# Decoder layer on eight cores: six own units instead of four ahead of the delta stage, four of them scaled in the projection stage

## The edit

Six own units (z of heads 0 to 5) are computed at the end of the projection stage instead of four, and four of them are scaled by VectorE in that stage instead of two; the two others are read first thing in the delta stage. Units 4 and 5 take the first bank again, so TensorE waits until units 0 and 1 have been read from it. `delta_order` leaves out the first six units, and has 58 units of filler instead of 60 in the same places, 16 quarters ahead of the first chunk's products as before. Three weight blocks are reloaded in the projection stage, as before.

```diff
-AHEAD_UNITS, RELOADED, SCALED = 4, 3, 2
+AHEAD_UNITS, RELOADED, SCALED = 6, 3, 4
...
     def half(self, use):
-        return self.two[use // 2][:, 256 * (use % 2):256 * (use % 2) + 256]
+        return self.two[use // 2 % 2][:, 256 * (use % 2):256 * (use % 2) + 256]
...
             for m in range(AHEAD_UNITS):
                 pe.wait_ge(late.loaded[m], 16)
+                if m >= 4:
+                    pe.wait_ge(flow.d_free, m // 2 * 2 - 2)
                 for k in range(KC):
...
-        banks_of, last_on, lent = [("n", None)] * 2 + [("d", None)] * 2, {"n": [0, 1], "d": [2, 3]}, True
+        banks_of, last_on, lent = [("n", None)] * 2 + [("d", None)] * 2 + [("n", 1)] * 2, {"n": [0, 1, 4, 5], "d": [2, 3]}, True
```

## The program it belongs to

```python
x = x + 0.5 * swiglu(rmsnorm(x, n_f1), f1_g, f1_u, f1_d)
h = rmsnorm(x, n_mix)
proj = h @ w_in
sc_b, sc_c, sc_x, qkv_pre, a_raw, b_raw, z, gate_a, gate_b = split_columns(proj)
conv_out, sc_buf = causal_dwconv(sc_c * sc_x, sc_buf, sc_w)
y_a = sc_b * conv_out
y_b, gdn_buf, gdn_s = gdn_mixer(qkv_pre, a_raw, b_raw, z, gdn_buf, gdn_s, gc_w,
                                a_log, dt_bias, norm_g, segments)
merged = jax.nn.sigmoid(gate_a) * (y_a @ w_a) + jax.nn.sigmoid(gate_b) * (y_b @ w_b)
x = x + merged @ w_o
x = x + 0.5 * swiglu(rmsnorm(x, n_f2), f2_g, f2_u, f2_d)
```

## Where the time went without the edit

| what | value |
|---|---|
| three timings | 1448.93, 1469.2, 1573.66 us (median 1469.2) |
| profiled execution, its own time | 1446.29 us |
| its span (slowest core; all cores 1436.4 to 1444.5) | 1444.5 us |
| TensorE busy, share of the span | 1378.0 us, 95% |
| VectorE / ScalarE / GpSimd busy | 852.6 / 519.1 / 574.1 us |
| granted TensorE clock, 950 to 1000 us | 1.00 |
| granted TensorE clock, 1000 to 1050 us | 0.93 |
| granted TensorE clock, 1050 to 1100 us | 0.97 |

### Its profile

One profiled execution on the slowest core, in us unless ns is written; L12 is line 12 of the kernel. 1 busy time (PEld: TensorE's weight loads), 2 busy tenths in 40 slices (PEclk: granted clock), 3 DMA queues, 4 the chain that ended last, 5 costly groups with the idle time before them and its releaser, 6 DMA issues. The chain is left out here.

```text
span 1444.5 us, 25372 instructions; the slowest of 8 cores (1436.4 to 1444.5 us)
## 1 busy us (share of the span) xinstructions
PE 1378.0 (95%) x10003; PEld 1335.6 (92%) x10003; DVE 852.6 (59%) x1617; ACT 519.1 (36%) x941; POOL 574.1 (40%) x509
## 2 busy tenths in 40 slices
PE   3999999999999999999989999998999999999997
PEld 3999999999999999999989898998889978999997
DVE  7864765748476675847576767774766653332211
ACT  5524333333334333343474766411242135212001
POOL 1245665656566565657445222087420012000000
PEclk9999999999999999999999999999999999999999
DMA  7001101111110111111210343474856652489980
GB/s 211 16 30 59 59 30 59 59 45 44 59 59 30 59 45 44 59 59 40 77 49 15 98 101 98 103 221 149 253 155 191 201 149 84 132 268 330 330 284 16
DMA packets 95925, 157.88 MB, mean 109 GB/s; under 512 B 25536, under 2 KB 62784, under 8 KB 95808
## 3 DMA queue, kind: packets, MB, share of 16 engines
q1 hardware_dynamic: 95808, 156.26, 34.5%
HBM read 140.64 MB, written 15.59 MB: 108 GB/s over the span
## 5 line engine op out<-in xcount | busy, mean ns | idle before, releaser
L503 POOL TENSOR_TENSOR ffn_w_lo<-g_w_raw,ffn_w_hi 128x512 fp32r<-128x512 f32 x217 | 289.3, 1343 | 245.8 <-ACT ffn_w_hi L883 242.4
L754 PE MATMUL ffn_bank<-ffn_h,ffn_w_hi 128*128 128x396 f32 x592 | 203.0, 343 | 0.0
L753 PE MATMUL ffn_bank<-ffn_h,ffn_w_hi 128*128 128x396 f32 x592 | 202.3, 342 | 0.1
L755 PE MATMUL ffn_bank<-ffn_h,ffn_w_lo 128*128 128x396 f32 x592 | 202.4, 342 | 0.0
L883 ACT ACTIVATE ffn_w_hi<-g_w_raw 128x512 fp32r<-128x512 f32 x217 | 134.1, 628 | 152.1 <-PE ffn_bank L755 49.4
L1137 DVE SCALAR_TENSOR_TENSOR g_x<-ffn_bank,g_x 128x396 f32<-128x396 f32 (+1 forms) x372 | 170.3, 526 | 8.8 <-PE ffn_bank L202 6.6
L2526 PE MATMUL two_bank<-own_h,late_late_raw 128*128 128x136 f32 (+2 forms) x832 | 123.2, 295 | 7.5 <-DVE dlt_gate L2676 7.2
L200 PE MATMUL prj_bank<-prj_h,prj_w_hi 128*128 128x396 f32 (+1 forms) x384 | 127.0, 331 | 0.8 <-DVE prj_h L1711 0.8
L201 PE MATMUL prj_bank<-prj_h,prj_w_hi 128*128 128x396 f32 (+1 forms) x384 | 124.3, 324 | 0.0
L202 PE MATMUL prj_bank<-prj_h,prj_w_lo 128*128 128x396 f32 (+1 forms) x384 | 124.0, 323 | 0.0
L2526 PEld LDWEIGHTS two_bank<-own_h,late_late_raw 128*128 128x128 f32 x832 | 108.2, 195 | 10.9 <-issue 8.4
(11 more groups left out here) (343 smaller groups left out, 3091.0 us busy)
## 6 DMA issues: line engine op xcount, KB each, us to landing
late_late_raw<-in_w_in SPq DMA_DIRECT2D x56, 512.0 KB, 4.6
g_w_raw<-in_ffn_w_gate SPq DMA_DIRECT2D x22, 512.0 KB, 4.7
g_w_raw<-in_ffn_w_down SPq DMA_DIRECT2D x22, 512.0 KB, 4.4
g_w_raw<-in_ffn_w_up SPq DMA_DIRECT2D x21, 512.0 KB, 4.4
g_w_raw<-in_w_in SPq DMA_DIRECT2D x17, 512.0 KB, 5.6
scratch_kv<-prj_out SPq DMA_DIRECT2D x16, 528.0 KB, 3.0
fin_w_ring<-in_ffn_w_gate SPq DMA_DIRECT2D x16, 512.0 KB, 19.2
fin_w_ring<-in_ffn_w_up SPq DMA_DIRECT2D x16, 512.0 KB, 19.7
```

The source lines that it names most:

```text
L503: pool.tensor_tensor(lo, self.source(g, pair, name), hi.bitcast(F32), ALU.subtract).then_inc(self.lo_done, 1)
L753: pe.matmul(out, w_hi[:, kc, :], hi, start=first and kc == 0, stop=False, skip_group_check=True)
L754: pe.matmul(out, w_hi[:, kc, :], lo, start=False, stop=False, skip_group_check=True)
L755: mm = pe.matmul(out, w_lo[:, kc, :], hi, start=False, stop=kc == KC // 2 - 1, skip_group_check=True)
```

## Measured

Slower: a run takes 0.61% more time than it did.

The changed kernel is slower: its median is 1453.14 us (lowest 1448.18), that of the kernel before, run beside it, 1448.26 us (lowest 1443.14). Over all executions the medians are 4.9 us apart. In some executions, whatever the kernel, two cores of a die or all four are granted a lower clock; the ratio leaves out most of these, and the means by die further down leave out every die with a core whose mean granted clock is 0.98 or less. The ratio is 1.0061 with a 95% interval from 1.0038 to 1.0083, some 9 us. It still holds times of 1469.55 and 1469.70 us; the times under 1460 us have means of 1452.0 (14) and 1445.3 us (12), 6.7 us apart. So the loss is some 7 to 9 us.

The account below looks back on a forecast made before the run. TensorE, busy for 95% of the span, was taken as the bound; -3.8 - 0.5 + 2 = -2.3 us, and from 1446.29 us (profiled) and 1448.93 us (lowest timing) it expected 1446 us, range 1441 to 1468.

Parts of the forecast that it names:

- Step 1: End of projection stage: two more units fit into TensorE's 6.42 us gap before GpSimd ends, -3.8 us.
- Step 2: End of delta stage: filler of 3.94 us behind the last norm sums goes, leaving a new wait, +2 us.
- Step 3: Start of delta stage: weight ring, five blocks ahead instead of seven, runs dry; 3 to 6 us slower, outside the sum.
- early units that outlast GpSimd: End of projection stage: units run past GpSimd's end; 3 to 6 us slower, about 1453 us, outside the sum.
- Step 4: First 64 products behind the hand-over: shorter gap returns up to 2.6 us of clock loss, counted as -0.5 us.

## Review

### Why the prediction was wrong

**The outcome and its cause.** The prediction was a gain of 2.3 us; the kernel became slower by 0.6% (0.4 to 0.8%), some 7 to 9 us. The cause is not that two units run in the projection stage. It is that `delta_order` then has the same 16 quarters of filler ahead of the first chunk and hands out all later filler two units too early. With six units ahead but the order of before restored from the first chunk on (8 quarters there instead of 16), the slowest core of a die took 1441.4 us on average, the kernel before beside it 1441.9. With only four units ahead but the order of the change, it took 1448.6 us against 1443.7 for the kernel before beside it, and the ratio to the kernel before was 1.0042 (1.0007 to 1.0078); the changed kernel, measured apart, has 1448.7. The loss has three parts, which are named below in turn: a bare end of the delta stage, waits for weight blocks, and a fall of TensorE's clock.

**Step 1, the gap at the hand-over: wrong, and the first step that failed.** The prediction read from the timeline of core 0 that GpSimd closes the projection stage 4.6 us after TensorE's last early unit, so that two more units would fit in for nothing (-3.8 us). In that execution this core was the exception. The seven other cores of the same execution looked like core 3, in the kernel before:

```profile
991.32 7.57 PE L1619 MATMUL two_bank<-own_h,late_late_raw 128*128 128x136 f32 x64
...
997.91 0.30 POOL L251 TENSOR_TENSOR flow_sys_x<-flow_sys_x,flow_outer 128x60 f32<-128x60 f32 x1
...
1000.56 7.65 PE L2526 MATMUL two_bank<-own_h,late_late_raw 128*128 128x136 f32 x64 [1.66 <-DVE dlt_gate L2676]
```

GpSimd ends at 998.2, TensorE at 998.9: TensorE closes the stage itself, and the 1.66 us are the hand-over, to which the profile counts VectorE's first read of the delta stage. Two units more lengthen the stage by 3.7 us (9.84 to 13.54 on the mean core) and shorten the delta stage by as much. So there is no saving on a core like this one. There is one where GpSimd is late, and such cores are not rare: in the kernel before with only the filler order changed, five of eight cores had a gap of 2.8 to 6.5 us there. But the two units ahead with the order of before brought 0.5 us on the slowest core of a die (1441.4 against 1441.9, with standard errors of 0.9 and 0.5), where the sum had 3.8.

GpSimd is late where its last steps run beside VectorE's convolution. Core 0 of the kernel before, where they do, and core 3, where they are over by then:

```profile
990.86 4.02 DVE L1787 SCALAR_TENSOR_TENSOR prj_conv<-prj_pre,g_tables,prj_conv 128x1051 f32<-128x1051 f32 x3
992.40 1.30 POOL L251 TENSOR_TENSOR flow_sys_x<-flow_sys_x,flow_outer 128x60 f32<-128x60 f32 x1
```

```profile
991.22 0.32 POOL L251 TENSOR_TENSOR flow_sys_x<-flow_sys_x,flow_outer 128x60 f32<-128x60 f32 x1
993.02 4.02 DVE L1787 SCALAR_TENSOR_TENSOR prj_conv<-prj_pre,g_tables,prj_conv 128x1051 f32<-128x1051 f32 x3
```

The same subtraction takes 1.30 us in the one place and 0.32 in the other, and the substitution ends 3.1 us later on core 0 (995.3 against 992.2), though the steps up to 989.6 and 989.9 us had kept pace. That the one slows the other is read from this overlap and was not tried apart.

**Step 2, the end of the delta stage: the mechanism right, the size too small.** It said that the filler behind the last norm sums, 32 products of 3.94 us, would be gone, and counted 2 us for the bare wait. The gap grew from 0.86 to 3.12 us (2.3 us, as said), but behind it the 128 products of the final stage took 17.3 us instead of 15.06 on the mean core, since the granted clock falls to 0.50 in the gap or within 1.3 us behind it, for 3.4 or 6.8 us: together 4.5 us. This was the term that was too small, by 2.5 us. With two units of filler held back for the end, both numbers returned to 0.9 and 15.06 us on every core, and the mean core gained 2.6 us.

**Step 3, the weight blocks: named only as the way in which it could go wrong.** The prediction gave this, or early units that outlast GpSimd, as the way to a slower kernel, 3 to 6 us or about 1453 us, and left it out of the sum. The median of 1453.14 us agrees by luck: the measured loss is 7 to 9 us, and the saving of step 1 that did not come, the end and the clock have their share in it. Six of the eight cores waited 0.4 to 4.5 us for a weight block. TensorE on core 3 of the changed kernel, at unit 11:

```profile
1019.08 2.05 PE L2379 MATMUL dlt_a_bank<-dlt_state,dlt_k_g 128*128 128x128 f32 x16
1024.71 3.87 PE L2528 MATMUL two_bank<-own_h,late_late_raw 128*128 128x156 f32 x16 [3.59 <-DMA late_late_raw<-in_w_in]
```

And the requests for transfers of the same core, at the start of the delta stage (start, time over which they were issued, last the count):

```profile
1009.09 4.51 SPq L2272 DMA_DIRECT2D dlt_x_inv_g<-scratch_x  x8
...
1014.59 7.57 SPq L213 DMA_DIRECT2D late_late_raw<-in_w_in  x7
1022.20 0.70 SPq L2259 DMA_DIRECT2D dlt_k_g<-scratch_kv  x1
```

Where the stage begins only five blocks are in the ring or on their way instead of seven, and the next ones are requested behind the operands of the first chunk, at 1014.6 us; TensorE wants one at 1021.1. In the kernel before the same request goes out at 1011.5 (core 3) and two units more stand before it. The block asked for at 1014.59 landed 10.1 us later, at 1024.67, and 1.3 us behind the 512 KB of the sample state (`dlt_sample_state`), which had been asked for just before it. With the blocks of three units cut to 64 KB the slowest core of a die was 4.7 us faster (1444.0 against 1448.7), but three cores still waited 2.2 to 3.2 us, for the first of these small blocks, which on core 0 landed 8.4 us after its request and 0.2 us behind the sample state. With two of the blocks asked for in the projection stage at full size, and two units of filler held back for the end, no core waited. The Trainium skill, "DMA: Bandwidth & Descriptors", section "Queues, rings and completion order", states that each DMA engine consumes the descriptors of a ring in their order; by that rule a block's transfer begins behind what was asked for before it, and the traces agree with the 1.3 and 0.2 us. The prediction had the count, five blocks ahead instead of seven, but put no wait for it into the sum.

**Step 4, the clock: the sign wrong.** It counted 0.5 us of clock as regained. The kernel before lost little by the clock on seven of its eight cores, 0 or 1.7 us, and 5.1 on core 0 (one minus the granted clock, summed over 990 to 1300 us). The changed one lost 3.4 to 11.9 us there. One part comes with the longer waits: at the end on all cores, behind the wait for a block on three, behind a long hand-over on two. Another stands around 1050 us, where TensorE pauses for 1.2 us in a stretch with little work, and where some cores fall to half clock for 10.2 or 13.7 us. A fall of 13.7 us costs 6.2 us, as measured between two cores of one die in one execution, both without a wait for a block (263.82 against 257.64 us from the first chunk to the final stage). In the changed kernel three of eight cores fell so, with four units ahead and the new order seven. Over the six profiled executions with the new order it was two to seven of eight each, over the two with the old order (the kernel before, and six units ahead with the order of before) none of sixteen. So it goes with the order of the filler; which products of it bring the fall about, and what decides on one core, was not tried and stays open. The Trainium skill, "TensorE: Matmul & The Clock Gate", section "Part 1: The HAM clock gate", has the gate pass half or all of the pulses, by how busy TensorE has been, and says that one kernel runs a different number of slow products from run to run; the trace agrees, with 0.50 and 1.00 on two cores at the same products.

**What was gained, and not predicted.** The new order cuts the waits on the recurrent state from 5.5 to 3.1 us on every core; what in the order does it was not tried. With two units of filler held back for the end and the blocks of three units loaded to an eighth, the mean core took 1436.2 us, 4.4 under the kernel before (1440.6). On a core with hardly a block wait (0 or 0.7 us) and no fall near 1050 us the changed kernel is already a little faster: cores 0, 4 and 6 need 447.3 to 447.7 us from the first early unit to the end, the seven cores of the kernel before with a short hand-over 447.4 to 449.5. But the metric is the slowest of eight, and the block waits and the fall hit some of them: the mean core lost 1.3 us (1441.9 against 1440.6), the slowest of a die 5.0 (1448.7 against 1443.7), and the slowest of all eight 7 to 9.

### What to carry to other kernels

Before a gap is filled, look at it on every core and in more than one execution: here the gap of 6.42 us was on the slowest core alone and 1.7 us on the seven others, and in another execution with the same projection stage five cores had 2.8 to 6.5 us. Work that is taken off the front of a list of filler shifts all that is behind it; the count of filler at the start, the reserve for the end and the depth of the ring of loads have to move with it, or the gain turns into waits at places far from the edit. Where the slowest core counts, a wait that comes on some cores costs more than its mean: with three weight blocks cut to an eighth the mean core gained 1.8 us and the slowest of a die 4.7. Even a block of 64 KB landed only behind the 512 KB asked for before it, so the list of requests at the start of a stage is to be read for its order, and not for its sizes alone.

### What the hardware showed that was not expected

A pause of TensorE of 3.1 us cost another 1.5 to 2.8 us behind it, as 128 products took 16.58 to 17.84 us instead of 15.06. One of 0.9 us cost nothing there, and the usual 1.7 us of the first hand-over next to nothing (64 products took 7.65 us behind it and 7.57 before). A single fall of the clock in a stretch where small products and filler alternate lasted from about 1049 to 1062 us, though TensorE was busy for 2.00 us of each 2, and the same program fell or did not fall there from core to core. GpSimd's steps of the substitution took 1.20 to 1.50 us each wherever they ran wholly beside VectorE's convolution (L1787), and 0.24 to 0.64 us where none of it ran, from 980 us on and on all cores of the kernel before, the changed one and the two with the filler ahead of the first chunk changed; their sizes differ, but the same 128x60 step has 1.30 and 0.32.
